# Layer-norm sums over channel tiles: eight products with ones on TensorE, or additions on GpSimd and one product

## What was changed

GpSimd adds the eight tiles into `lnsum[:, 0, :]` as the convolution finishes them, and the eight squares into `lnsum[:, 1, :]`; TensorE then has one product with ones for each sum, the second behind n = 29. A square now waits until the one two before it has been added. `lnsum` lies on the bytes of `h_smp`, whose clearing moves behind the second product.

```diff
+    lnsum = place("lnsum", [P, 2, TOK], F32, r_ring + 12 * 8192)
...
-        pool.memset(h_smp[:, :, :].bitcast(F32), 0.0).then_inc(smp_zero, 1)
...
+        for j in range(1, TC):
+            pool.wait_ge(conv_done, j + 1)
+            if j > 1:
+                pool.wait_ge(mean_summed, j - 1)
+            pool.tensor_tensor(lnsum[:, 0, :], mix[:, 0, :] if j == 1 else lnsum[:, 0, :], mix[:, j, :], ALU.add)\
+                .then_inc(mean_summed, 1)
+        for j in range(TC):
+            pool.wait_ge(sq_ready, j + 1)
+            if j == 0:
+                pool.tensor_copy(lnsum[:, 1, :], sq[:, 0, :]).then_inc(sq_used, 1)
+            else:
+                pool.wait_ge(sq_used, j)
+                pool.tensor_tensor(lnsum[:, 1, :], lnsum[:, 1, :], sq[:, j % 2, :], ALU.add).then_inc(sq_used, 1)
+        pool.wait_ge(var_full, 1)
+        pool.memset(h_smp[:, :, :].bitcast(F32), 0.0).then_inc(smp_zero, 1)
...
         def mean():
-
-            pe.wait_ge(conv_done, TC)
-            for j in range(TC):
-                mm = pe.matmul(ps[:, 6, 0:TOK], ones[:, :], mix[:, j, :], start=(j == 0), stop=(j == TC - 1))
-            mm.then_inc(mean_full, 1)
-
-        def var(p):
-            pe.wait_ge(sq_ready, 2 * p + 2)
-            for j in range(2 * p, 2 * p + 2):
-                mm = pe.matmul(ps[:, 7, 0:TOK], ones[:, :], sq[:, j % 2, :], start=(j == 0), stop=(j == TC - 1))
-            mm.then_inc(sq_used, 1)
+            pe.wait_ge(mean_summed, TC - 1)
+            pe.matmul(ps[:, 6, 0:TOK], ones[:, :], lnsum[:, 0, :], start=True, stop=True).then_inc(mean_full, 1)
+
+        def var():
+            pe.wait_ge(sq_used, TC)
+            pe.matmul(ps[:, 7, 0:TOK], ones[:, :], lnsum[:, 1, :], start=True, stop=True).then_inc(var_full, 1)
...
-            if 26 <= n < 30:
-                var(n - 26)
+            if n == 29:
+                var()
...
                     if p:
-                        act.wait_ge(sq_used, p)
+                        act.wait_ge(sq_used, j - 1)
                     act.activation(sq[:, j % 2, :], mix[:, j, :], ACT.Square).then_inc(sq_ready, 1)
...
-        dve.wait_ge(sq_used, 4)
+        dve.wait_ge(var_full, 1)
```

More of the change, by code:

```diff
@@ L323, in build @@
     sq_used = sem("sq_used")
+    mean_summed = sem("mean_summed")
+    var_full = sem("var_full")
     var_ready = sem("var_ready")
```

## The program it belongs to

```python
def layernorm(x, g, b):
    xf = x.astype(jnp.float32)
    mu = jnp.mean(xf, axis=-1, keepdims=True)
    var = jnp.mean(jnp.square(xf - mu), axis=-1, keepdims=True)
    y = (xf - mu) * lax.rsqrt(var + EPS) * g.astype(jnp.float32) + b.astype(jnp.float32)
    return y.astype(x.dtype)
...
        c, cb = causal_dw_conv(u, conf_bufs[l], conf_dw_w[l], conf_dw_b[l])
        c = jax.nn.silu(layernorm(c, conf_ln_g[l], conf_ln_b[l]))
...
        h = h + jnp.concatenate([c, r_out], axis=-1) @ w_out[l]
```

## Where the time went without the edit

| what | value |
|---|---|
| median of three executions | 1544.65 us |
| the profiled execution: its own time, its span | 1546.77 us, 1544.8 us |
| TensorE matmul busy | 1426.0 us (92%) |
| VectorE busy | 633.8 us (41%) |
| ScalarE busy | 238.8 us (15%) |
| GpSimd busy | 128.2 us (8%) |
| chain that ended last, by engine | PE 46%, DMA 43%, DVE 5%, ACT 4% |

### One profiled run, no edit

One profiled execution on the slowest core, in us unless ns is written; L12 is line 12 of the kernel. 1 busy time (PEld: TensorE's weight loads), 2 busy tenths in 40 slices (PEclk: granted clock), 3 DMA queues, 4 the chain that ended last, 5 costly groups with the idle time before them and its releaser, 6 DMA issues.

```text
span 1544.8 us, 18186 instructions
## 1 busy us (share of the span) xinstructions
PE 1426.0 (92%) x7555; PEld 814.2 (53%) x7555; DVE 633.8 (41%) x1233; ACT 238.8 (15%) x387; POOL 128.2 (8%) x113
## 2 busy tenths in 40 slices
PE   6999998999999999989999989999999899988996
PEld 4888887788865333333333333333333333335895
DVE  4698743654463323223222322322232232227565
ACT  4100155533310000000000000000000000005433
POOL 2000000133100000000000000000000000003232
PEclk9999999999999999999999999999999999999998
DMA  9935340254559999999999999999999999995551
GB/s 286 276 139 207 117 110 1 62 142 136 220 206 384 421 421 421 422 420 421 421 421 421 421 421 420 421 421 421 421 422 420 420 422 420 421 417 165 150 162 57
DMA packets 149853, 482.67 MB, mean 312 GB/s; under 512 B 8313, under 2 KB 90785, under 8 KB 99682
## 3 DMA queue, kind: packets, MB, share of 16 engines
q1 hardware_dynamic: 148426, 475.46, 78.8%
q0 software_dynamic: 912, 2.89, 0.7%
q10 hardware_dynamic: 432, 3.15, 0.5%
HBM read 479.06 MB, written 3.42 MB: 312 GB/s over the span
## 4 chain that ended last, share of the span: by engine, by line
PE 46%; DMA 43%; DVE 5%; ACT 4%; issue 1%; POOL 1%; DVEq 0%; ACTq 0%; SPq 0%; POOLq 0%
DMA ring<-in_w_up_dram 42%; PE ps L654 15%; PE ps L948 13%; PE ps L970 3%; PE ps L782 2%; PE ps L784 2%; PE ps L783 2%; ACT ring_r L1118 2%; DVE ring_r L1437 2%; PE ps L912 1%; POOL acc L554 1%; PE ps L630 1%; DVE zt L1731 1%; PE ps L668 1%; PE ps L803 1%
## 5 line engine op out<-in xcount | busy, mean ns | idle before, releaser
L948 PE MATMUL ps<-ring,xwin 128*64 128x512 f32 x1984 | 456.2, 600 | 62.9 <-DMA ring<-in_w_up_dram 62.8
L1665 DVE TENSOR_TENSOR hT<-hT,ps 128x528 f32<-128x528 f32 x256 | 171.5, 701 | 380.2 <-PE ps L912 378.9
L948 PEld LDWEIGHTS ps<-ring,xwin 128*64 128x64 f32 x1984 | 152.9, 137 | 320.2 <-issue 320.2
L654 PE MATMUL ps<-xT,ring 128*128 128x264 f32 x1024 | 233.1, 390 | 0.0
L970 PE MATMUL ps<-ring,hid 128*64 128x512 f32 x1024 | 228.5, 599 | 0.0
L654 PEld LDWEIGHTS ps<-xT,ring 128*128 128x128 f32 x1024 | 196.4, 192 | 34.1
L912 PE MATMUL ps<-sel,ysb 64*128 64x264 f32 x1024 | 162.7, 418 | 1.5 <-DVE ysb L1657 0.8
L912 PEld LDWEIGHTS ps<-sel,ysb 64*128 64x128 f32 x1024 | 87.2, 185 | 114.1 <-issue 100.8
L970 PEld LDWEIGHTS ps<-ring,hid 128*64 128x64 f32 x1024 | 71.0, 137 | 140.3 <-issue 129.6
L1213 ACT ACTIVATE sgl<-ps 64x512 f32<-64x512 f32 x32 | 18.8, 588 | 571.8 <-PE ps L948 571.8
L598 POOL COPY xwin<-xTs 128x1024 f32 x31 | 32.4, 1046 | 844.3 <-PE ps L948 824.5
(11 more groups left out here) (323 smaller groups left out, 1220.0 us busy)
## 6 DMA issues: line engine op xcount, KB each, us to landing
ring<-in_w_gate_dram SPq DMA_DIRECT2D x128, 1024.0 KB, 26.4
ring<-in_w_up_dram SPq DMA_DIRECT2D x128, 1024.0 KB, 26.0
ring<-in_w_down_dram SPq DMA_DIRECT2D x128, 1024.0 KB, 26.4
ring<-in_w_in_dram SPq DMA_DIRECT2D x32, 512.0 KB, 8.8
ring<-in_w_in_dram SPq DMA_DIRECT2D x16, 1024.0 KB, 7.8
ring<-in_w_out_dram SPq DMA_DIRECT2D x16, 1024.0 KB, 5.9
ring<-in_w_pg_dram SPq DMA_DIRECT2D x16, 1024.0 KB, 6.0
ring<-in_w_ple_dram SPq DMA_DIRECT2D x2, 1024.0 KB, 6.2
```

The source lines that it names most:

```text
L654: mm = pe.matmul(ps[:, n % 3, 0:TOK], w, rhs[:, k, :], start=(k == 0), stop=(k == kt - 1))
L948: mm = pe.matmul(ps[part * WIN:(part + 1) * WIN, 0, :], window(k), weights(2 * j + part)[:, kk * F:(kk + 1) * F], start=(k == 0), stop=(k ...
L1665: dve.tensor_tensor(pair, pair, ps[:, b:b + 2, 0:TOK], ALU.add).then_inc(sems["added"], 1)
```

## Expected

TensorE was taken to bound the kernel where the change acts. Gains of 7.1, 4.08 and 1.6 us (12.8), less a 3.4 us wait and 0.8 us slowing, gave 8.6 us and 1536.0 us, range 1532.5 to 1541.0.

## On the chip

About level: a run takes 0.41% less time than it did.

The changed kernel took 1540.5 us (median of 11 runs, 1536.93 to 1542.71), the kernel before, run on the same chip, 1547.27 us (11 runs). The ratio is 0.9959 with a 95% interval of 0.9952 to 0.9967: by this ratio 6.3 us faster, clear of the noise, and less than the 8.6 us forecast.

The account below looks back on a forecast made before the run.

Parts of the forecast that it names:

- TensorE's queue bounds this stretch: In the input projection products follow each other without a gap; the only idle time is a 4.08 us wait.
- the 4.08 us wait would go: TensorE's wait between the tiles for the third pair of squares is taken away, 4.08 us of the 12.8 us.
- a shorter stretch moves everything behind it: What leaves TensorE's queue moves all behind it forward, also the experts' weight stream, whose buffers are given free by products.
- the products taken out are worth 7.1 us: Seven of eight products leave each sum: mean 3.7 to about 0.5 us, squares 4.4 to about 0.5, together 7.1.
- TensorE would carry the shorter queue without a stop up to tile 29: TensorE, no longer stopped, is through tile 29 at about 255.1 us and then needs all eight squares added.
- The mean was taken to be a plain gain of 3.2 us: The mean's sum on TensorE falls from 3.7 to about 0.5 us, counted within the 7.1 us.
- the last four squares: ScalarE makes them behind the decays, which start 4 us earlier; squares begin at about 252.0 us instead of 256.04.
- The new wait for the additions: Behind tile 29: GpSimd additions at 1.5 us each end at about 258.4 us; TensorE waits some 3.4 us.
- the additions for the mean have time enough: On GpSimd: only the last two additions for the mean follow the end of the convolution.
- the slow clock would come back by half: The tile behind the old wait gets 1.6 us back; the new wait may slow its tile by half, 0.8 us.
- The way to a slower end: At 2.3 us for each of fifteen additions, VectorE's convolution and recurrence slip past waiting tiles: about 1550 us; slower chance 0.03.
- the forecast had 12.8 less 3.4 and 0.8: Input projection: 7.1 us products, 4.08 us wait and 1.6 us slow tile, less new wait and slowed tile: 8.6 us.

## Review

### Why the prediction was right in the main and its gain 2.3 us too large

The main cause of the measured 6.3 us: in the kernel before, TensorE stopped for 4.08 us in the middle of the input projection and then ran at a slow clock that cost about 1.8 us more. It stopped for the third pair of squares, which ScalarE makes only behind the decays; with two buffers for the squares each pair has to be multiplied before the next can be made, so the products of this pair stood between tiles 28 and 29. The change takes the products of the squares out from between the tiles. When all eight were kept on TensorE, and only moved behind tile 29 with a buffer for each square, the kernel was as much faster (ratio 0.9959, and 0.9959 for the change). The fewer products also take 6.2 us out of TensorE's queue, but the changed kernel gives as much away again: two new waits, 1.62 us for a gate and 2.39 us for the last additions on GpSimd, 1.8 us of slow clock behind them and a few tenths.

The steps of the prediction, one by one; the stretch named here runs from the first gate product behind tile 23 to the first product of the output projection.

- That TensorE's queue bounds this stretch and that the 4.08 us wait would go: right. That a shorter stretch moves everything behind it, the weight stream of the experts too: right, 6.06 us in the stretch and 6.3 us in the whole; in the profiled executions, of which the changed one lost 1.5 us ahead of the stretch, the products that read the streamed weights start at 480.3 us instead of 484.5 and the last of them at 1384.9 us instead of 1389.3.
- That the products taken out are worth 7.1 us: too much. The busy times summed there hold overlapping ends. From start to start eight products take 3.56 us and one 0.45, so the fourteen taken out are worth 6.2 us.
- That TensorE would carry the shorter queue without a stop up to tile 29: this is the step that failed. The mean was taken to be a plain gain of 3.2 us. In the kernel before, the gate products behind tile 25 came only 1.5 us after ScalarE had read the gate before them out of the PSUM bank that they write, and 1.62 us of the mean's 3.1 went into waiting for that. With only the mean's tiles added on GpSimd the kernel was no faster that could be measured (ratio 0.9993, 0.9984 to 1.0002). For the same reason the last four squares began 2.1 us earlier after the first gate product behind tile 23 (46.73 us instead of 48.86), and not 4 us.
- The new wait for the additions, forecast at 3.4 us: the mechanism was right and the size a little off. It was 2.39 us; four additions took 4.76 us, 1.19 each instead of the 1.5 forecast. With the last four squares left to TensorE as products the wait was gone and the kernel took 1537.54 us, ratio 0.9943. That the additions for the mean have time enough: right, their product starts without a wait.
- That the slow clock would come back by half, 0.8 us: it came back whole in the trace. It costs about 1.8 us in the trace before and 1.8 us after.
- The way to a slower end, GpSimd and VectorE holding each other up with 2.3 us for each addition: they did, but less. The additions took 0.74 to 1.50 us, four scans of the recurrence 4.38 us instead of 2.44. About 1.3 of the 2.39 us of wait can have come of it, by an estimate: four additions at 0.74 us with the same gaps of 0.15 would have taken 3.4 us instead of 4.76.

In sum: 6.2 us of products and 4.08 us of wait, less 1.62, 2.39 and about 0.2 that comes with the second wait, is 6.1 us; the forecast had 12.8 less 3.4 and 0.8. That it was not further off is partly luck, as the forecast wait was 1.0 us too long. The range of 1532.5 to 1541.0 us held the 1540.5, near its upper end; the forecast time of 1536.0 us also started from 1544.65 us for the kernel before, whose median over eleven runs was 1547.27.

### What to carry to other kernels

When work is taken off the engine that bounds a stretch, look up how long each thing it will need next had been ready when it came for it; the smallest of these gaps (1.5 us here, of a saving of 3.1) is about all that the first saving can bring, whatever its own size. A wait in the middle of a queue costs more than its length if the clock falls behind it; here it was removed without doing less work, by more buffers and a later place for the consumer. And work given to an idle engine is not free if its result closes a chain: the last of the additions, not their sum, is what TensorE waited for.

### What the runs showed of the hardware

GpSimd and VectorE hold each other up. An addition of 128 x 264 on GpSimd took 0.74 us at best and 0.94 to 0.95 us beside VectorE's scans, and a scan took 0.67 us alone and up to 1.17 us beside the additions (kernel after, by line: duration ns min/median/max, first and last start):

```profile
L557 POOL TENSOR_TENSOR lnsum<-lnsum,sq x7: 739/940/1502, 231.7 to 259.7; 128x264 f32<-128x264 f32 x7
```

```profile
L1434 DVE TENSOR_TENSOR_SCAN mix<-R,T x8: 665/904/1167, 221.6 to 260.0; 128x256 f32<-128x256 f32 x8
```

The longest addition, 1.50 us, is the first of the last four. It began inside a multiplication on VectorE, which took 1.26 us, as in the kernel before; the second, beside the scans, took 0.95 us (timeline of the kernel after):

```profile
255.52 1.26 DVE L1432 TENSOR_TENSOR T<-T,lxc 128x1056 f32<-128x1056 f32 x1 [1.15 <-ACT T L1126]
255.88 1.50 POOL L557 TENSOR_TENSOR lnsum<-lnsum,sq 128x264 f32<-128x264 f32 x1 [16.02 <-ACT sq L1165]
...
257.53 0.95 POOL L557 TENSOR_TENSOR lnsum<-lnsum,sq 128x264 f32<-128x264 f32 x1
```

With the last four squares left to TensorE as products, the same scans:

```profile
L1440 DVE TENSOR_TENSOR_SCAN mix<-R,T x8: 665/666/691, 220.8 to 257.8; 128x256 f32<-128x256 f32 x8
```

The Trainium skill, "SBUF — State Buffer", section "Who interferes with whom", says that a VectorE instruction with two SBUF inputs contends with a GpSimd instruction that reads SBUF. The trace agrees: the scan has two such inputs, the addition reads SBUF, and both sides grew (0.67 to 1.17 us, 0.74 to 0.95 us).

The same wait did not always cost the same. Behind the 2.39 us wait of the changed kernel TensorE was granted 0.52 of its 2.4 GHz, about its lower level of 1.2 GHz, then 0.92 (columns: stretch in us, its length and the busy time of PE, of PEld, DVE, ACT and POOL, then PEclk, DMA share, GB/s):

```profile
258.30:260.70 2.40, 0.01 (x2) 0.00 (x1) 2.40 (x3) 2.13 (x3) 2.06 (x3) 1.00 0.00 0
260.70:263.00 2.30, 2.30 (x5) 1.81 (x6) 2.20 (x8) 2.25 (x3) 1.03 (x1) 0.52 0.01 4
263.00:270.00 7.00, 7.00 (x30) 5.93 (x29) 4.30 (x2) 0.00 (x0) 0.77 (x1) 0.92 0.01 2
```

Behind the 2.38 us wait of the kernel in which GpSimd adds only the squares, and the mean keeps its eight products, it stayed at full speed:

```profile
259.50:261.90 2.40, 0.04 (x1) 0.00 (x0) 2.40 (x3) 2.11 (x2) 2.08 (x3) 1.00 0.00 0
261.90:264.20 2.30, 2.28 (x10) 1.99 (x11) 2.23 (x4) 2.27 (x3) 1.51 (x1) 1.00 0.04 7
```

Behind the 4.08 us wait of the kernel before it was granted 0.70 over the next 2.3 us and 0.85 over the 6.9 us after that, and behind the 4.09 us wait of the kernel in which GpSimd adds only the mean's tiles 0.50 over 2.3 us and 0.74 over 7.0 us: 1.8 us and 3.0 us lost. So with the same wait ahead of it a stretch differs by 1 to 2 us from one trace to another. Executions of one kernel differ too: of the eleven of the changed kernel the shortest (1536.93 us) has the highest mean granted clock, 0.991, and the two longest (1542.71 and 1542.37 us) 0.986 and 0.987.

This would explain why the profiled execution of the kernel with only the squares added has the shorter stretch (from the first gate product behind tile 23 to the output projection 69.71 us, against 70.14 us) although by its times it gains, if anything, less than the whole change (ratio 0.9970, 0.9958 to 0.9982, against 0.9959, 0.9952 to 0.9967). What decides whether the clock falls was not tried.
